# Keys from x times its scale, with the norm and the shift applied as the keys leave PSUM

**Profile.** The page is one execution under the profiler, slowest core; times in us unless marked ns, Lnnn a source line. Parts: engine busy times, 40 slices in busy tenths (PEclk is TensorE's granted clock), DMA queues, the critical chain, the costliest instruction groups (busy, mean ns, idle before and its releaser), DMA issues.

```text
span 612.7 us, 10467 instructions; the slowest of 8 cores (609.0 to 612.8 us)
## 1 busy us (share of the span) xinstructions
PE 586.0 (96%) x4426; PEld 555.4 (91%) x4426; DVE 328.9 (54%) x688; ACT 181.0 (30%) x284; POOL 58.1 (9%) x44
## 2 busy tenths in 40 slices
PE   0889999999999999999999999999999999999996
PEld 0868899999999999977779999999998899999996
DVE  4667586434344958987789553600113022266774
ACT  5467733131110531000020123810002411165552
POOL 0000031210202900000000424000000000000000
PEclk9979999999999999999999999999999899999999
DMA  8989963615038999868778899999999499999941
GB/s 234 331 279 223 306 237 95 179 37 172 1 105 263 296 331 310 223 156 212 214 213 279 235 280 306 312 264 271 271 269 251 117 266 266 274 273 321 304 139 40
DMA packets 37919, 140.21 MB, mean 229 GB/s; under 512 B 4208, under 2 KB 4336, under 8 KB 37616
## 3 DMA queue, kind: packets, MB, share of 16 engines
q1 hardware_dynamic: 37872, 139.54, 78.2%
HBM read 138.41 MB, written 1.11 MB: 228 GB/s over the span
## 4 chain that ended last, share of the span: by engine, by line
PE 93%; DMA 2%; ACT 2%; SPq 1%; DVE 1%; issue 0%; DVEq 0%; ACTq 0%
PE ps L1191 45%; PE ps L1183 12%; PE ps L1429 7%; PE ps L1319 7%; PE ps L1162 3%; PE ps L1431 3%; PE ps L1139 3%; DMA xT<-x_t 2%; PE ps L1282 2%; PE ps L1348 2%; PE ps L1244 2%; PE ps L1169 1%; PE ps L1118 1%; ACT h L665 1%; SPq L389 1%; PE ps L1126 1%
## 5 line engine op out<-in xcount | busy, mean ns | idle before, releaser
L1191 PE MATMUL ps<-hown,ring 128*128 128x144 f32 (+1 forms) x896 | 118.0, 293 | 0.0
L1191 PEld LDWEIGHTS ps<-hown,ring 128*128 128x128 f32 x896 | 116.8, 190 | 0.0
L937 DVE SCALAR_TENSOR_TENSOR conv<-glu,vec,conv 128x192 f32<-128x192 f32 x240 | 81.6, 416 | 0.0
L1191 PEld LDWEIGHTS ps<-h,ring 128*128 128x128 f32 x512 | 64.8, 194 | 4.5 <-ACT h L665 2.6
L1191 PE MATMUL ps<-h,ring 128*128 128x144 f32 x512 | 66.4, 292 | 2.2 <-ACT h L665 2.1
L1429 PE MATMUL ps<-hidp,m2hi 128*128 128x288 f32 x256 | 63.1, 341 | 0.0
L1431 PE MATMUL ps<-hidp,m2lo 128*128 128x144 f32 x248 | 57.0, 230 | 0.0
L1429 PEld LDWEIGHTS ps<-hidp,m2hi 128*128 128x128 f32 x256 | 47.7, 189 | 0.0
L1431 PEld LDWEIGHTS ps<-hidp,m2lo 128*128 128x128 f32 x248 | 47.5, 192 | 0.0
L705 DVE TENSOR_TENSOR m2lo<-ring,m2hi 128x1024 fp32r<-128x1024 f32 x32 | 38.0, 1223 | 16.0 <-ACT m2hi L503 16.0
L503 ACT ACTIVATE m2hi<-ring 128x1024 fp32r<-128x1024 f32 x32 | 33.1, 1054 | 10.4 <-PE ps L1429 6.6
(11 more groups left out here) (211 smaller groups left out, 880.6 us busy)
## 6 DMA issues: line engine op xcount, KB each, us to landing
ring<-w_shared SPq DMA_DIRECT2D x232, 512.0 KB, 6.4
xT<-x_t SPq DMA_DIRECT2D x8, 576.0 KB, 12.1
xraw<-x_rows SPq DMA_DIRECT2D x8, 512.0 KB, 9.5
ring<-w_mine SPq DMA_DIRECT2D x6, 512.0 KB, 6.4
dist<-dist_t SPq DMA_DIRECT2D x1, 2080.0 KB, 13.4
rope<-rope_t SPq DMA_DIRECT2D x1, 1024.0 KB, 15.8
xo<-x_own SPq DMA_DIRECT2D x1, 576.0 KB, 9.1
y_t<-outb SPq DMA_DIRECT2D x2, 288.0 KB, 2.3
```

What stands on the lines that cost most here:

```text
L937: dve.scalar_tensor_tensor(grid(conv[:, k, :]), src, w, grid(conv[:, k, :]), ALU.mult, ALU.add).then_inc(cv, 1)
L1191: mm = pe.matmul(out, slot(u)[:, k, :], rhs(k), start=(first and k == 0), stop=(last and k == KB - 1))
```

**Starting point.**

| what | before |
|---|---|
| time, median of 3 runs | 615.31 us (614.63 to 615.61) |
| the profiled execution's own time | 614.56 us |
| its span on the slowest core | 612.7 us (all cores 609.0 to 612.8 us) |
| PE, DVE, ACT busy | 586.0, 328.9, 181.0 us (96%, 54%, 30%) |
| DMA | 140.21 MB, mean 229 GB/s |
| chain that ended last | PE 93%, DMA 2%, ACT 2% |

**Task.**

```python
def _rmsnorm(x, g):
    xf = x.astype(jnp.float32)
    y = xf * lax.rsqrt(jnp.mean(xf * xf, axis=-1, keepdims=True) + EPS)
    return (y * g.astype(jnp.float32)).astype(x.dtype)
...
    mod = jax.nn.silu(cond) @ w_mod + b_mod              # of context and of latent tokens
    sh1, sc1, g1, sh2, sc2, g2 = jnp.split(mod[:, None, :], 6, axis=-1)
    h = _rmsnorm(x, norm1_g) * (1.0 + sc1) + sh1         # (128 + 1024, 1024)
    u, q, k, v, rg, bg = jnp.split(h @ w_in, split_idx, axis=-1)
    k = _rope_2d(k.reshape(B, L, 4, 256) * 256 ** -0.5)  # q alike; latent tokens only
    # conv branch from u; retention from q, k, v; gates rg, bg; then
    x = x + g1 * ((ga * a + gb * b) @ w_out)
    x = x + g2 * (jnp.square(jax.nn.relu(h2 @ w_mlp1)) @ w_mlp2)
```

**Change tried.** x is no longer loaded ahead of the weights. Block k of x is issued right behind the two units of modulation pair k, the last block together with the one before it. The moving data of the key products is now x * scale, without norm and shift; two more columns, the context's and the latent tokens' shift, ride along in the third column group (386 columns). The squares, their sum and rinv are made beside first_k: the column sums stand in block 7 of 8, the rows in block 8. As a key unit leaves PSUM, VectorE multiplies it by rinv and copies the two shift columns, and ScalarE adds the shift. The block for the own tokens (hown) gets norm and shift in two passes of VectorE behind first_k. Rotary and distance tables are loaded behind the second of the "MB" units. The order of items is changed: two MB units and head 1's first key unit stand ahead of head 0's queries, and head 1's second key unit stands right behind head 0's scores. TensorE starts with 10 idle products in place of 30, and without waiting for x.

```diff
...
+X_BEHIND = {pair[1]: [k] for k, pair in enumerate(PAIRS[:KB - 1])}
+X_BEHIND[PAIRS[KB - 2][1]] += [KB - 1]
...
-    items = [("K01", 0), ("Q", 0)]
-    for h in range(1, H):
+    items = [("K01", 0)] + m() + [("K", 1, 0), ("Q", 0)] + m() + [("Q", 1), ("SC", 0), ("K", 1, 1)]
+    for h in range(2, H):
...
-        rinv = at("rinv", [T], tmp_off)
+        sq, sqsum = at("sq", [2, T], kt_off), at("sqsum", [T], W + KB * P * 4)
...
+        group_cols = lambda g: slice(g * GN, (g + 1) * GN + (2 if g == G3 - 1 else 0))
+        group_width = lambda g: GN + (2 if g == G3 - 1 else 0)
+        normed_k = lambda h, x: 2 * (2 * h + x) + 2
...
-                for k in range(KB):
-                    sp.dma_start(xT[:, k, :], x_t[k]).then_inc(ld_x[k], 16)
...
+                    for k in X_BEHIND.get(u, ()):
+                        sp.dma_start(xT[:, k, 0:T], x_t[k]).then_inc(ld_x[k], 16)
+                    if u == ("MB", 0, 1):
+                        sp.dma_start(rope[:, :, :], rope_t).then_inc(ld_rope, 16)
                         sp.dma_start(dist[:, :, :], dist_t).then_inc(ld_dist, 16)
-                        sp.dma_start(rope[:, :, :], rope_t).then_inc(ld_rope, 16)
...
-                def copy_k(h, x):
-                    act.wait_ge(pe_split, DONE["K", h, x])
-                    if h:
-                        act.wait_ge(sc_full, h)
-                    act.activation(kt[:, x, :].rearrange("p (g n) -> p g n", g=G3), ps[:, G3 * x:G3 * x + G3, 0:GN],
-                                   ACT.Copy).then_inc(k_cp, 1)
+                def shift_k(h, x):
+                    act.wait_ge(k_nm, normed_k(h, x))
+                    for w, sl in ((0, slice(0, CTX)), (1, lat)):
+                        last = act.activation(kt[:, x, sl], kt[:, x, sl], ACT.Identity, bias=kshift[:, x, w:w + 1])
+                    last.then_inc(k_cp, 1)
...
+                def square_x(k):
+                    act.wait_ge(ld_x[k], 16)
+                    if k >= 2:
+                        act.wait_ge(sqs_ok, max(1, k - 2))
+                    act.activation(sq[:, k % 2, :], xT[:, k, 0:T], ACT.Square).then_inc(sq_ok, 1)
+                high(0)
+                square_x(0)
                 for k in range(KB):
-                    act.wait_ge(ld_x[k], 16)
-                    act.activation(sq[:, k, :], xT[:, k, :], ACT.Square).then_inc(sq_ok, 1)
+                    act.wait_ge(mod1_ok, k + 1)
+                    for w, sl in ((0, slice(0, CTX)), (1, lat)):
+                        last = act.activation(hhi[:, k, sl], xT[:, k, sl], ACT.Copy, scale=scale1[:, k, w:w + 1])
+                    last.then_inc(h_hi, 1)
+                    for w in (0, 1):
+                        sl = slice(w * P, (w + 1) * P)
+                        last = act.activation(hown[:, k, sl], xT[:, k, sl], ACT.Copy, scale=scale1[:, k, w:w + 1])
+                    last.then_inc(h_own, 1)
+                    if k == 0:
+                        high(1)
+                    if k + 1 < KB:
+                        square_x(k + 1)
                 act.wait_ge(rcol_full, 1)
-                act.activation(rms[:, :], ps[:, 5, 0:TT], ACT.Sqrt, bias=epsc[:, :]).then_inc(r_sqrt, 1)
-                high(0)
+                act.activation(rms[:, :], ps[:, 6, 256:256 + TT], ACT.Sqrt, bias=epsc[:, :]).then_inc(r_sqrt, 1)
+                high(2)
                 for g in range(G3):
                     act.wait_ge(rrow_full, TT // G3 * (g + 1))
-                    act.activation(rinv[:, g * GN:(g + 1) * GN], ps[:, g, 0:GN], ACT.Copy).then_inc(rrow_ok, 1)
-                high(1)
-                def affine(out, k):
-                    for w, sl in ((0, slice(0, CTX)), (1, lat)):
-                        last = act.activation(out[:, k, sl], xT[:, k, sl], ACT.Identity, scale=scale1[:, k, w:w + 1],
-                                              bias=mod[:, M_SH1 + k, w:w + 1])
-                    return last
-                for k in range(KB):
-                    act.wait_ge(mod1_ok, k + 1)
-                    act.wait_ge(xr_ok, k + 1)
-                    affine(hhi, k).then_inc(h_hi, 1)
-                    affine(xT, k).then_inc(h_aff, 1)
-                    act.wait_ge(h_aff, k + 1)
-                    act.activation(hown[:, k, :], xT[:, k, 0:2 * P], ACT.Copy).then_inc(h_own, 1)
-                high(2)
...
-                dve.wait_ge(sq_ok, 1)
-                for k in range(1, KB):
+                def add_square(k):
                     dve.wait_ge(sq_ok, k + 1)
                     if k > 1:
                         dve.wait_ge(sqs_ok, k - 1)
-                    dve.tensor_tensor(sq[:, 0, :], sq[:, 0, :], sq[:, k, :], ALU.add).then_inc(sqs_ok, 1)
-                dve.wait_ge(r_sqrt, 1)
-                dve.reciprocal(rcol[:, :], rms[:, :]).then_inc(rcol_ok, 1)
-                low(0)
-                for g in range(G3):
-                    dve.wait_ge(rrow_ok, g + 1)
-                    x_g = xT[:, 0, g * GN:(g + 1) * GN]
-                    last = dve.tensor_tensor(x_g, x_g, rinv[:, g * GN:(g + 1) * GN], ALU.mult)
-                last.then_inc(xr_ok, 1)
-                def normed(k):
-                    dve.tensor_tensor(xT[:, k, :], xT[:, k, :], rinv[:, :], ALU.mult).then_inc(xr_ok, 1)
+                    dve.tensor_tensor(sqsum[:, :], sq[:, 0, :] if k == 1 else sqsum[:, :], sq[:, k % 2, :],
+                                      ALU.add).then_inc(sqs_ok, 1)
...
+                    shift = ps[:, 7, 4 * k:4 * k + 2]
+                    dve.tensor_scalar(mod[:, M_SH1 + k, :], shift, v(V_BM + M_SH1 + k, 1), None, ALU.add)
+                    dve.tensor_scalar(hhi[:, k, T:], shift, v(V_BM + M_SH1 + k, 1), None, ALU.add)
...
+                def low_x(k):
+                    dve.wait_ge(h_hi, k + 1)
+                    dve.wait_ge(h_own, k + 1)
+                    for w, sl in ((0, slice(0, CTX)), (1, lat)):
+                        dve.scalar_tensor_tensor(hlo[:, k, sl], xT[:, k, sl], scale1[:, k, w:w + 1], hhi[:, k, sl].bitcast(F32),
+                                                 ALU.mult, ALU.subtract)
+                    dve.tensor_tensor(hlo[:, k, T:], mod[:, M_SH1 + k, :], hhi[:, k, T:].bitcast(F32),
+                                      ALU.subtract).then_inc(h_lo, 1)
+                def norm_k(h, x):
+                    dve.wait_ge(pe_split, DONE["K", h, x])
+                    if h:
+                        dve.wait_ge(sc_full, h)
+                    by_group = lambda t_: t_.rearrange("p (g n) -> p g n", g=G3)
+                    dve.tensor_tensor(by_group(kt[:, x, :]), ps[:, G3 * x:G3 * x + G3, 0:GN], by_group(rinv[:, :]),
+                                      ALU.mult).then_inc(k_nm, 1)
+                    dve.tensor_copy(kshift[:, x, :], ps[:, G3 * x + G3 - 1, GN:GN + 2]).then_inc(k_nm, 1)
+                low(0)
                 pair_rows(0)
                 pair_mod(0)
                 low(1)
-                normed(1)
-                pair_rows(1)
                 for k in range(KB):
+                    if k == KB - 2:
+                        add_square(KB - 1)
                     if k + 1 < KB:
+                        pair_rows(k + 1)
                         pair_mod(k + 1)
-                    dve.wait_ge(h_hi, k + 1)
-                    dve.wait_ge(h_own, k + 1)
-                    dve.tensor_tensor(hlo[:, k, :], xT[:, k, :], hhi[:, k, :].bitcast(F32), ALU.subtract).then_inc(h_lo, 1)
-                    if k + 2 < KB:
-                        normed(k + 2)
-                        pair_rows(k + 2)
+                    if k + 1 < KB - 1:
+                        add_square(k + 1)
+                    low_x(k)
+                    if k == KB - 2:
+                        dve.wait_ge(r_sqrt, 1)
+                        dve.reciprocal(rcol[:, :], rms[:, :]).then_inc(rcol_ok, 1)
                 low(2)
...
+                        dve.wait_ge(rrow_ok, G3)
+                        norm_k(0, 0)
+                        norm_k(0, 1)
+                        dve.wait_ge(h_own, KB)
+                        dve.tensor_tensor(hown[:, :, :], hown[:, :, :], each(rinv[:, 0:2 * P], KB), ALU.mult).then_inc(own_n, 1)
+                        dve.wait_ge(own_n, 1)
+                        by_kind = hown[:, :, :].rearrange("p k (w n) -> p k w n", w=2)
+                        dve.tensor_tensor(by_kind, by_kind, mod[:, M_SH1:M_SH1 + KB, :].unsqueeze(3).to_broadcast([P, KB, 2, P]),
+                                          ALU.add).then_inc(own_ok, 1)
                         dve.wait_ge(ld_rope, 16)
                         rotate_k0(0)
+                        rotate_k1(0)
...
+                def norm_columns():
+                    pe.wait_ge(sqs_ok, KB - 1)
+                    for t in range(TT):
+                        mm = pe.matmul(ps[:, 6, 256 + t:257 + t], sqsum[:, t * P:(t + 1) * P], ones_d[:, 0:1], start=True, stop=True)
+                    mm.then_inc(rcol_full, 1)
+                def norm_rows(g):
```

(94 more changed lines are left out.)

**Outcome.** Run time went down by 0.67%.

| what | before | after |
|---|---|---|
| time, median of 5 runs each | 615.31 us | 610.60 us (609.76 to 613.08) |
| ratio | | 0.9933, 95% interval 0.991 to 0.9956 |
| span of the slowest core | 612.7 us | 607.9 us (all cores 605.4 to 607.9) |
| PE, DVE, ACT busy | 586.0, 328.9, 181.0 us | 585.7, 339.2, 170.2 us |
| chain that ended last | PE 93%, DMA 2%, ACT 2% | PE 94%, DMA 2%, ACT 1% |

The account below looks back on a forecast made before the run. The prediction took TensorE as the bound nearly everywhere, with only the start empty, where transfers would then set the pace. From 615.3 us it took 9 us for the earlier keys' end and added a 1.6 us wait: about 608 us, range 603 to 613.5.

Parts of the forecast that it names:

- Transfers set the pace of the new start: At the start: fetching 14.6 MB up to the last modulation pair, not TensorE at 4.9 us a block, sets the pace.
- The keys' end near 66 us: End of the first two key units: comes near 66 us, 9 us earlier than before.
- The last pair was put at 49 us: Start, last modulation pair's weights: 3.9 MB fetched by 16 us, the rest in 33 us, landing near 49 us.
- The rate came as forecast: Transfers at the start: 241 GB/s up to 16 us, then 332 GB/s at a full DMA share.
- The work behind the pair's arrival: Last pair to keys' end: sums 1.1 us, blocks and low parts 8.5, norm columns 2.2, norm rows 3.8, waiting about 1.
- The norm rows: Work moved in among the last key blocks: the norm rows take 3.8 us of TensorE.
- the microsecond of waiting for the squares: Among the last key blocks: about 1 us of waiting for the late squares.
- The first product was put near 15 us: Start of the kernel: the first key matmul can start near 15 us, against 37.13 us before.
- The new wait of 1.6 us behind the first scores: Second head's unit behind the first scores: waits for their weighting, 1.29 us, a small third product and a latency.
- What follows keeps the gain: After the keys and new wait: TensorE stays busy and the ring of weights ahead, so the gain is kept.

**Why the prediction was right, and where its steps missed.**

**The main cause.** The gain comes from the start: a block of keys no longer waits for all of x and its norm. The first key product moved from 37.1 to 21.6 us and the end of the first two key units from 74.9 to 65.9 us on the slowest core (from 73.0 to 65.4 on average over the eight). The new order of the loads is part of it: with the norm kept out of h but x loaded ahead of the weights as before, the first units ended at 81.4 us and the kernel took 624.0 us, 9.0 us more than the kernel before and 13.4 more than the change. The other half alone was not run; it could not start a block early, since the norm needs all of x.

**Transfers set the pace of the new start: right.** The prediction had the last modulation pair's arrival decide the end. The sums of that pair began at 52.64 us, just as its second unit, issued at 33.7 us, had landed. Extra idle products that kept TensorE's clock up from 14 to 20 us (1.00 in place of 0.50 on core 1) sped the first blocks but left the time at 611.2 us; on the slowest core the waits for the pairs grew to 1.6 to 2.1 us. The Trainium skill, "TensorE: Matmul & The Clock Gate", section "What's actually happening", gives the clock two levels, 1.2 GHz when idle and 2.4 GHz when busy. The trace of core 1 agrees: at 0.50 the second pair's sums took 1.94 us, at full clock 1.07.

**The keys' end near 66 us: right, by two errors that cancel, which is luck.** The last pair was put at 49 us; its sums started at 52.6, after a wait. The rate came as forecast (324 to 327 GB/s), and by 49.0 us the core had moved 14.7 MB, as much as was counted up to the last pair. But by 52.64 us it had moved 15.9 MB, so about 1.3 MB of transfers issued behind the pair had moved ahead of its last bytes, which is 4 us at that rate. A weight unit took a median of 16.1 us from issue to landing in the first 60 us. The work behind the pair's arrival was put at 17 us and took 65.9 - 52.6 = 13.2. The norm rows were priced at 3.8 us, from rows whose granted clock was 0.57, and took 2.3, of which 1.9 came on top of the other products (59.45 to 60.71 us and 61.85 to 62.44); the microsecond of waiting for the squares did not come. On three other cores the same work took 14.7 us, as their clock fell to 0.50 for a time behind the norm columns; the sum had no such term. The first product was put near 15 us and came at 21.6: the sums of the first pair could start only at 13.3 us and those of the second, which stand ahead of it, at 19.7.

**The new wait of 1.6 us behind the first scores: right.** The trace shows 1.51 us, on every core.

**"What follows keeps the gain": the step that failed.** It missed a term of 2.3 us, about half of the 4.7 us that were gained. The two columns added to each block of h lengthened the region of x and h by 128 bytes, and moved the tiles of the split weights, with all behind them, that much further away from it; every split product takes one of its two tiles from either side. A key unit went from 12.59 to 12.83 us (six later units, 1.4 us) and the stage of the 512-column products from 67.57 to 68.40 us. In the kernel before, 128 unused bytes between the two regions gave 68.42 us in that stage and 1.15 us in the six units, and cost 2.2 us of time (ratio 1.0039, 1.0023 to 1.0054); in the changed kernel 384 bytes more brought that stage back to 67.56 us, though the time did not show it (611.9 us). So the bytes alone give 2.0 of the 2.3 us; the rest, in the key units, stays open. The term is most of what lies between the 608 us of the forecast and the measured 610.6, inside the range.

**What to carry to other kernels.**

When a start waits for a whole input only to normalise it, look whether norm and shift commute with the product, but reorder the loads with it: here the algebra with the old loads made the kernel slower, since the first weights then landed behind all of x. Price work that moves at the clock of the stretch it moves to, not of the one it leaves. When a tile grows by a few bytes, compare the durations of untouched matmuls before and after, and test with an unused pad in the old kernel.

**What the runs showed of the hardware.**

Where the moving and the stationary tile lie in SBUF changes the pace of long split products by 1.5 to 2% (1.15 us in 432 products of 384 columns, 0.85 us in 192 of 512 columns, which begin every 0.23 us). The stage with 192 products of 512 columns took 67.57 us with 36,864 bytes (72 x 512) from the start of the tile xhi to that of phi, 68.42 with 36,992, and 67.56 with 37,376 (73 x 512). Moving both tiles together by 32 bytes did nothing to it. In these runs the lower region stood at only two places, 32 bytes apart, so a rule on the distance and one on the place of the upper tile alone both fit; moving both tiles together by 128 bytes would tell them apart and was not run. Plain fp32 products of 144 columns, whose tiles z and ring also moved apart by the change, took 286 ns in both kernels. The Trainium skill, "TensorE: Matmul & The Clock Gate", section "Step-by-step: what each phase is for", says that the engine reads moving data and weights through two independent ports, so that loading weights takes no bandwidth from a running matmul. No run here measures the ports by themselves; what makes the tiles' places count is open, as is whether a period shorter than 512 bytes would do.

Behind the norm columns the granted clock fell to 0.50 for a time on three of the eight cores of the changed kernel and on six with more idle products at the start. TensorE had had work without a gap since the last pair's sums, the norm columns (18 products of one column, 2.15 us) among it. It cost each of these cores 1.5 us. The other cores ran the same products and stayed at 1.00.

Core 0's recorded clock was 1.00 from 16 to 28 us though its products took as long as those of core 1 with 0.50 there (1.94 us for a pair's sums, against 1.07 later). There the durations, not the clock row, tell the level.
